# Modulation products in 512-column runs for each array quadrant, loaded one feature chunk at a time

## The chip, the cores and the metric

One core of one Trainium2 chip runs the whole program. The metric is the device time of one execution in microseconds: the median of the runs of a kernel, lower being better.

## What is computed

The program is one inference step of a two-layer hybrid backbone. Layer 0 has latent attention beside a convolution module, layer 1 a gated DeltaNet, and both end in a mixture of experts. Ahead of each half of a layer the tokens are normalised and modulated; the shifts, scales and gates come from one product of the conditioning vector with a 1024 x 6144 matrix for each layer. There are two conditioning vectors, one for the 128 context tokens and one for the 512 latent tokens.

```python
def modulation(cond, w, b):
    return (jax.nn.silu(cond) @ w + b)[:, None, :]

def modulate(h, shift, scale):
    return h * (1.0 + scale) + shift
```

All values are f32.

## The kernel before

**The product.** For each layer, `cond` (2 rows) times `w_mod` (1024 x 6144) is made on TensorE with `cond` as the stationary operand, so each matmul has 2 output rows. Four output quadrants, at partitions 0, 32, 64 and 96, are used side by side. `block_rows` (L306) makes one block of 512 columns: quadrant `j` takes 128 columns, over all eight chunks `k` of 128 features.

```python
for k in range(k0, k1):
    for j in range(4):
        c0 = (k - k0) * 512 + j * P
        m = pe.matmul(out[32 * j:32 * j + 2, :], cond[:, k, :], w[:, c0:c0 + P], start=(k == 0), stop=(k == KC - 1))
```

The first four blocks of layer 0 (the shift and scale ahead of the first mixer) are made at once in `mod_pe` (L320), from four loads of 2 MB. The other 20 are cut into 40 steps of half a block, each with a load of 1 MB in runs of 512 columns (`step_load`, L298; two buffers, so load `i` waits for step `i - 2`) and a `mod_step` (L335) that is put between other work of PE: ten between the gated products of the input stage, two behind the key/value products, four between the transposes of the query heads (`in0_pe`, L541), and 24 in the units of attention (`attn0_pe`, L879, list `step_at`). A unit is one head of one token tile.

**Queues.** All weights go over the SP queue (hardware descriptors), in the order in which they are written: `mod_sp` (L289), then `in0_sp` (L506). The residual rows X go over the POOL queue (software descriptors) in `load_pool` (L233), 2.5 MB in rows of 1024 values, followed there by small loads of gains and bias for the modulation rows. Both queues run on the same 16 DMA engines.

**Start.** `mod_pe` waits for X (`small_loaded`), then makes blocks 0 and 1, transposes normalised tiles 0 and 1, and makes blocks 2 and 3. ACT squares X in `norm0_act` (L405) once X is there, and then copies the column rows out of bank 6 (L413). DVE scales the tiles (L428) and adds bias and gains in `mod_columns` (L340). The latent products (L469) of PE need the modulated tiles; the gated products (L553) follow them.

**PSUM in the input stage.** Bank 7 collects raw rows of the steps, bank 3 and bank 4 the last of layer 0. The latent transposes use banks 0 and 1, 2 and 3, and 4 and 5; the query products 0 to 3; the key/value products 4 to 7; query heads 0 to 3, key heads all. Waits on `mod_raw` (ACT's copies of raw rows, L628) keep them apart.

**Finish.** POOL adds bias to the raw rows in `finish_rows` (L365), forms the scales (L374, L376), stores the rows in DRAM and later loads them broadcast. During attention DVE makes the convolution taps (L708) and the row maxima of the scores (L1024), ACT the exponentials (L973) and the copies of transposed probabilities (L985).

Of the kernel before, what the change touches and what calls it, by code (L numbers as in the profile page):

```python
# [25 lines left out]
NT = 5  # L26
# [86 lines left out]
def build_program(nc, I, O):  # L113
    with ExitStack() as ctx:
        def sb(name, shape, dt=F32):
# [7 lines left out]
                 "moe0_cleared": ("pad_stored", 32), "moe1_cleared": ("pad_stored", 96), "moe1_x0": ("pad_stored", 160), "moe1_x1": ("small_loaded", 48), "moe1_x2": ("mod_bias", 256),  # L123
# [6 lines left out]
                 "hd_cp": ("mod_vec_ev", 3), "hd_silu": ("cond_ready", 1), "hd_rk": ("in_hT_act", 10), "hd_knT": ("mod_raw", 6),  # L130
# [102 lines left out]
        def load_pool(pool):  # L233
# [7 lines left out]
            for l in range(2):  # L241
                load_chunk_gains(pool, l)
# [19 lines left out]
        gain_row = view(small, 400, 2, 256)  # L262
# [8 lines left out]
        def step_block(i):  # L271

            if i < MSTEP_IN0:
                return 0, 4 + i // 2, i % 2
            if i < MSTEP_COL:
                return 1, (i - MSTEP_IN0) // 2, i % 2
            return 1, 4 + (i - MSTEP_COL) // 2, i % 2

        def step_psum(i):

            l, b, half = step_block(i)
            n = b - 4
            if b < 4:
                return bank(7, P, b * P)
            if l == 0:
                return bank(7, P, n * P) if n < 4 else bank(3, P) if n == 4 else bank(4, P, (n - 5) * P)
            return bank(7, P, n % 3 * P)

        def mod_sp(sp):  # L289
            vec = lambda v, n: v.rearrange("o (k x) -> (o k) x", x=P)[0:n]  # L290
            for l in range(2):
                sp.dma_start(cvec[24 * l:24 * l + 16, :], vec(I["b_mod"][l:l + 1, 0:2 * D], 16)).then_inc(S("mod_vec"), 16)
                sp.dma_start(cvec[24 * l + 16:24 * l + 24, :], vec(I["g_norm"][l, 0:1], 8)).then_inc(S("mod_vec"), 16)
            w = I["w_mod"][0].rearrange("(k p) n -> p k n", p=P)
            for b in range(NCB):
                sp.dma_start(first_slot[b].rearrange("p (k n) -> p k n", k=KC), w[:, :, b * 512:(b + 1) * 512]).then_inc(S(f"mod_w{b}"), 16)

        def step_load(sp, i):  # L298
            l, b, half = step_block(i)
# [3 lines left out]
            sp.dma_start(step_slot(i).rearrange("p (k n) -> p k n", k=4),  # L303
                         w[:, 4 * half:4 * half + 4, b * 512:(b + 1) * 512]).then_inc(S(f"mod_step_w{i % 2}"), 16)
# [15 lines left out]
        def mod_pe(pe):  # L320
# [5 lines left out]
            for b in range(NCB):  # L326
# [4 lines left out]
                block_rows(pe, first_slot[b], bank(6, P, b * P), 0, KC).then_inc(S("mod_col_mm"), 1)  # L331
# [3 lines left out]
        def mod_step(pe, i):  # L335
            l, b, half = step_block(i)
            pe.wait_ge(S(f"mod_step_w{i % 2}"), 16 * (i // 2 + 1))
            block_rows(pe, step_slot(i), step_psum(i), 4 * half, 4 * half + 4).then_inc(S("mod_step_mm"), 1)

        def mod_columns(dve, l):  # L340

            dve.wait_ge(S("mod_vecT"), 2 + l)
            v = bank(7).rearrange("p (s b q r) -> p s b q r", s=2, b=2, q=4)[:, :, :, :, 0:2]
            b = cvecT[:, 24 * l:24 * l + 16].rearrange("p (s b q) -> p s b q", s=2, b=2)
            g = cvecT[:, 24 * l + 16:24 * l + 24].rearrange("p (b q) -> p b q", b=2)
            out = [mcol[:, l, s].rearrange("p (b q) c -> p b q c", b=2) for s in range(2)]
            dve.tensor_tensor(out[0], v[:, 0], rep(b[:, 0], 2, 3), ALU.add)
            dve.scalar_tensor_tensor(out=out[1], in0=v[:, 1], scalar=1.0, in1=rep(b[:, 1], 2, 3), op0=ALU.add, op1=ALU.add)
# [3 lines left out]
        def quadrant_rows(v, q):  # L352
            return v.rearrange("o (b q x) -> q o b x", q=4, x=P)[q]

        def load_chunk_bias(pool, l):
            for q in range(4):
                pool.dma_start(bias_row[32 * q:32 * q + 2, :].rearrange("c (b x) -> c b x", x=P),
                               quadrant_rows(I["b_mod"][l:l + 1, 2 * D:6 * D], q).to_broadcast([2, 8, P])).then_inc(S("mod_bias"), 16)

        def load_chunk_gains(pool, l):  # L360
            for q in range(4):
                pool.dma_start(gain_row[32 * q:32 * q + 2, l].rearrange("c (b x) -> c b x", x=P),
                               quadrant_rows(I["g_norm"][l, 1:2], q).to_broadcast([2, 2, P])).then_inc(S("mod_bias"), 16)

        def finish_rows(pool, l):  # L365

            pool.wait_ge(S("mod_bias"), 192 + 64 * l)
            pool.wait_ge(S("mod_raw"), 3 + 3 * l)
# [4 lines left out]
            scale = raw_row[:, 4 * P:6 * P]  # L373
            pool.tensor_scalar(scale, scale, 1.0, None, ALU.add)  # L374
            pool.drain()
            pool.tensor_tensor(scale, scale, gain_row[:, l], ALU.mult)  # L376
            pool.drain()
            for q in range(4):
                pool.dma_start(modd[l].rearrange("c (b q x) -> q c b x", q=4, x=P)[q],
                               raw_row[32 * q:32 * q + 2, :].rearrange("c (b x) -> c b x", x=P)).then_inc(S("mod_stored"), 16)  # L380
# [159 lines left out]

        def in0_pe(pe):  # L541
# [22 lines left out]
            for j in range(2):  # L564
                if j == 1:
                    pe.wait_ge(S("mod_raw"), 1)
                for t in range(NT):
                    m = pe.transpose(psum[:, j * 1024 + t * P:j * 1024 + (t + 1) * P], proj[:, t, j * P:(j + 1) * P], ident)
# [6 lines left out]
            for t in range(NT):  # L575
                b = 2 * (t % 2)
                if t >= 2:
                    pe.wait_ge(S("in0_q_ev"), t - 1)
                for half in range(2):
                    for k in range(2):  # L580
                        c0 = k * H * QK + half * 384
                        m = pe.matmul(bank(b + half, 384), cqT[:, k, tok(t)], ring[:, 0, c0:c0 + 384],
                                      start=(k == 0), stop=(k == 1))
                m.then_inc(S("in0_q_mm"), 1)
            for i in range(KVT):
                b = 4 + 2 * (i % 2)
# [4 lines left out]
                pe.matmul(bank(b), ckvT[:, tok(i)], ring[:, 0, 1536:2048], start=True, stop=True)  # L591
                m = pe.matmul(bank(b + 1), ckvT[:, tok(i)], ring[:, 0, 2048:2560], start=True, stop=True)
# [7 lines left out]
            for h in range(H):  # L600
                if h in late_steps:
                    mod_step(pe, MSTEP_IN0 - late_steps[h])
                if h >= 2:
                    pe.wait_ge(S("in0_qT"), h - 1)
                for t in range(NT):
                    c0 = (h % 2) * 1024 + t * P
# [5 lines left out]
            for h in range(H):  # L612
                if h == 2:
                    pe.wait_ge(S("mod_raw"), 3)
# [15 lines left out]
        def in0_act(act):  # L630
# [13 lines left out]
            raw_out(act, GAP_STEP, raw_row[:, 4 * P:5 * P], bank(3, P))  # L644
            act.copy(raw_row[:, 0:4 * P], bank(7)).then_inc(S("mod_raw"), 1)
            for j in range(2):
                act.wait_ge(S("in0_latT"), j + 1)
                act.mul(cqT[:, j, :], psum[:, j * 1024:j * 1024 + T], PRM("g_q_lat")[:, j:j + 1]).then_inc(S("in0_latT_ev"), 1)
# [3 lines left out]
            for t in range(NT):  # L652
                b = 2 * (t % 2)
                act.wait_ge(S("in0_q_mm"), t + 1)
                act.copy(qraw[:, t, :].rearrange("p (a b) -> p a b", a=2),
                         psum[:, b * 512:(b + 2) * 512].rearrange("p (a b) -> p a b", a=2)[:, :, 0:384]).then_inc(S("in0_q_ev"), 1)
# [7 lines left out]
            for i in range(KVT):  # L664
                b = 4 + 2 * (i % 2)
                if i == 1:
# [4 lines left out]
                         bank(b).rearrange("p (h d) -> p h d", h=H))  # L671
                act.copy(vall[:, i, :], bank(b + 1)).then_inc(S("in0_kv_ev"), 1)
# [7 lines left out]
            for h in range(H):  # L680
                act.wait_ge(S("in0_qkT"), h + 1)
                act.mul(qT[0:QK, h, :], psum[0:QK, (h % 2) * 1024:(h % 2) * 1024 + T], gain_col(0)).then_inc(S("in0_qT"), 1)
# [2088 lines left out]
```

## Time and profile before

| what | us |
|---|---|
| median of 3 runs | 1632.24 |
| lowest and highest run | 1630.11, 1633.37 |
| span of the profiled execution | 1625.3 |
| TensorE busy | 1466.2 (90%) |
| modulation steps of attention and input stage | up to 351 after the start |

Of the profiled execution the page has the span from the first to the last instruction, and no time beside it; the three runs lie 4.8 to 8.1 us above the span. Times in rows are microseconds from the start of the span; `xN` is the number of instructions that a row stands for; what stands in brackets behind a row is the idle time of the engine just before it and what ended it. PE is TensorE, SP the engine that issues most loads.

### The profile page before, as it was taken

To read this page: it belongs to the slowest core of one execution; us is meant where nothing else is said; L and a number is where in the kernel's file an instruction comes from. 1 tells how busy PE (TensorE), PEld (TensorE's weight loads), DVE (VectorE), ACT (ScalarE), POOL (GpSimd) and SP (SyncE) were. 2 spreads that over 40 slices of the span, in tenths; PEclk is the share of its full clock that TensorE was granted. 3 is DMA by queue.
4 is the path that set the end of the run, shared out by engine and by line. 5 is a ranking of instruction groups with operands and counts; after the bars stand their busy time and mean duration, and the time that the engine had idled before them with its cause. 6 is when DMAs were issued, how large, how long until landed. Compare 5 with 4: busy or idle time off the path is not lost.

```text
span 1625.3 us, 33987 instructions
## 1 busy us (share of the span) xinstructions
PE 1466.2 (90%) x14700; PEld 1041.6 (64%) x14700; DVE 814.1 (50%) x1573; ACT 477.5 (29%) x1066; POOL 201.1 (12%) x201
## 2 busy tenths in 40 slices
PE   3999889999999999788999988989988999999993
PEld 2555467774568888455766767767755445688882
DVE  1356775662544343344655665665653625443433
ACT  2200653430300000164554554555422203000000
POOL 2200020010121211111110110110100002222211
PEclk9999989999999999898999998999999999999997
DMA  9674275644299999532111021012010433899985
GB/s 347 249 271 138 79 240 168 225 148 166 93 315 336 350 337 293 141 90 60 29 56 44 23 63 44 22 45 76 5 58 26 168 134 106 279 342 338 345 261 168
DMA packets 165557, 271.28 MB, mean 167 GB/s; under 512 B 7504, under 2 KB 107088, under 8 KB 164768
## 3 DMA queue, kind: packets, MB, share of 16 engines
q1 hardware_dynamic: 149568, 206.29, 37.7%
q0 software_dynamic: 15840, 62.83, 13.3%
q8 instruction: 116, 1.90, 0.5%
q14 instruction: 33, 0.27, 0.1%
HBM read 240.06 MB, written 36.36 MB: 170 GB/s over the span
## 4 chain that ended last, share of the span: by engine, by line
PE 65%; DVE 10%; issue 5%; ACT 4%; DMA 2%; DVEq 2%; POOL 0%; POOLq 0%; ACTq 0%; SPq 0%; PEldq 0%
PE psum L1601 14%; PE psum L873 8%; PE psum L2037 8%; PE psum L1612 7%; PE psum L2099 4%; PE psum L908 3%; PE psum L2049 2%; PE psum L2592 2%; PE psum L1593 2%; PE psum L887 2%; PE psum L1323 2%; PE psum L311 2%; PE psum L898 1%; DVE modN L2409 1%; PE psum L2186 1%
## 5 line engine op out<-in xcount | busy, mean ns | idle before, releaser
L2037 PE MATMUL psum<-hT,ring 128*128 128x384 f32 (+1 forms) x736 | 244.0, 457 | 0.7 <-ACTq L212 0.7
L2037 PEld LDWEIGHTS psum<-hT,ring 128*128 128x128 f32 x736 | 129.6, 196 | 34.6 <-issue 2.7
L1601 PEld LDWEIGHTS psum<-arena,ring 128*128 128x128 f32 x1152 | 131.1, 192 | 12.0 <-issue 10.0
L1601 PE MATMUL psum<-arena,ring 128*128 128x128 f32 x1152 | 132.0, 276 | 4.4 <-DVE arena L1635 4.4
L1673 DVE TENSOR_TENSOR arena<-arena,psum 128x256 f32<-128x256 f32 x34 | 14.3, 421 | 211.6 <-PE psum L1601 211.6
L708 DVE SCALAR_TENSOR_TENSOR arena<-arena,params_sb 128x655 f32<-128x655 f32 x120 | 106.0, 910 | 4.8
L2099 PEld LDWEIGHTS psum<-arena 32*32 32x32 f32 x5120 | 55.4, 111 | 65.7 <-issue 38.4
L2099 PE MATMUL psum<-arena 32*32 32x32 f32 x5120 | 64.2, 200 | 27.7 <-issue 17.2
L1545 POOL DMA_INDIRECT ysum<-arena,small x34 | 53.9, 1584 | 285.4 <-DVE arena L1643 284.8
L1656 ACT ACTIVATE arena<-psum 128x256 f32<-128x256 f32 x34 | 13.0, 383 | 222.3 <-PE psum L1601 222.3
L553 PE MATMUL psum<-hT,ring 128*128 128x512 f32 (+1 forms) x256 | 72.1, 438 | 0.7 <-ACT modN L423 0.7
L873 PE MATMUL psum<-ring,hT 128*128 128x512 f32 x160 | 70.8, 597 | 1.2 <-ACTq L212 1.2
L873 PE MATMUL psum<-ring,arena 128*128 128x512 f32 x160 | 70.9, 597 | 1.0 <-ACTq L212 1.0
L1635 ACT COPY arena<-psum 128x512 f32<-128x512 f32 x34 | 19.9, 585 | 168.3 <-PE psum L1593 168.3
L1612 PE MATMUL psum<-ring,arena 128*128 128x512 f32 x144 | 65.0, 594 | 1.3 <-DVE arena L1673 1.3
L1601 PEld LDWEIGHTS psum<-arena,hT 128*128 128x128 f32 x512 | 58.4, 192 | 3.8 <-issue 3.8
L1601 PEld LDWEIGHTS psum<-arena 128*128 128x128 f32 x512 | 58.4, 192 | 3.8 <-issue 3.8
L1323 PE MATMUL psum<-consts_sb 128*128 128x512 f32 x108 | 52.4, 642 | 8.5 <-POOLq L212 8.5
L2572 POOL TENSOR_TENSOR arena<-arena,consts_sb 128x640 f32<-128x640 f32 x8 | 10.5, 1316 | 394.8 <-PE psum L2149 384.3
L1612 PE MATMUL psum<-modN,arena 128*128 128x512 f32 x128 | 57.8, 595 | 1.2 <-DVE arena L1673 1.2
L1601 PE MATMUL psum<-arena 128*128 128x128 f32 x512 | 58.5, 276 | 0.0
L1601 PE MATMUL psum<-arena,hT 128*128 128x128 f32 x512 | 58.5, 276 | 0.0
(467 smaller groups left out, 2641.6 us busy)
## 6 DMA issues: line engine op xcount, KB each, us to landing
ring<-in_w_mod SPq DMA_DIRECT2D x24, 1024.0 KB, 5.1
ring<-in_m_w_gate SPq DMA_DIRECT2D x18, 1024.0 KB, 13.2
ring<-in_m_w_up SPq DMA_DIRECT2D x18, 1024.0 KB, 17.2
ring<-in_m_w_down SPq DMA_DIRECT2D x18, 1024.0 KB, 14.7
arena<-in_w_mod SPq DMA_DIRECT2D x16, 1024.0 KB, 5.1
modN<-in_m_w_down SPq DMA_DIRECT2D x16, 1024.0 KB, 16.0
ring<-in_c_w_in SPq DMA_DIRECT2D x24, 512.0 KB, 6.1
arena<-in_m_w_gate SPq DMA_DIRECT2D x8, 1024.0 KB, 13.5
```

What stands on the lines that cost most here:

```text
L311: m = pe.matmul(out[32 * j:32 * j + 2, :], cond[:, k, :], w[:, c0:c0 + P], start=(k == 0), stop=(k == KC - 1))
L553: m = pe.matmul(out, ring[:, s, c0:c0 + P], hT[:, k, o:o + n], start=(k == 0), stop=(k == KC - 1))
L708: m = dve.scalar_tensor_tensor(out=acc[:, fc, :], in0=src, scalar=conv_w(fc, k), in1=acc[:, fc, :], op0=ALU.mult, op1=ALU.add)
L873: m = pe.matmul(out_bank(l, n), lhs[:, k, tok(t)], ring[:, OUT_SLOT[l][nb], k * 512:(k + 1) * 512], start=(k == 0), stop=(k == KC - 1))
L887: m = pe.matmul(bank(b, n0), qT[0:QK, h, tok(qt)], kT[0:QK, h, k0 * P:k0 * P + n0], start=True, stop=True)
L908: m = pe.matmul(bank(6, VD, h * VD), PTs[u % 2][:, tok(j)], vall[:, k0 + j, h * VD:(h + 1) * VD], start=(j == 0), stop=(j == nk - 1))
L1323: pe.matmul(bank(4), ident, consts[:, 0:512], start=True, stop=True)
L1545: pool.indirect_dma_start(out=ysum[l], out_offset=bass.IndirectOffsetOnAxis(ap=idx, axis=0), in_=yb[q], in_offset=None, compute_op=ALU.add ...
L1601: m = pe.matmul(bank((2, 4)[half] + (1, 3)[half] * q, P, f * P), gu_slot[s][:, c0:c0 + P], xgT[:, q, k, :], start=(k == 0), stop=(k == KC ...
L1612: m = pe.matmul(bank(5 + nb), hidT[:, q, k, :], dn_slot[s][:, k * D + nb * 512:k * D + nb * 512 + 512], start=(k == 0), stop=(k == 1))
L2037: m = pe.matmul(bank(un % 2, w), ring[:, s, c0k:c0k + P], hT[:, k, o:o + w], start=(k == 0), stop=(k == KC - 1))
L2099: m = pe.matmul(bank(b, 32, 32 * i)[QD(q), :], lhs(5 * g + i, q), rhs(5 * g + i, q), start=True, stop=True)
```

## The change

A block becomes 2048 columns: each quadrant takes 512 columns, and a step takes one chunk of 128 features of it. A step load is still 1 MB, and a first load 2 MB, now in runs of 2048 columns (8 KB) in place of 512 (2 KB). A step has 4 products of 512 columns in place of 16 of 128. The rows of a chunk lie in another order, so the small loads, `mod_columns` and `finish_rows` follow it. In the input stage the raw rows need only bank 7 and bank 3, so latent transposes, query products, key/value products and query heads move to other banks, with other waits. In attention the steps stand in units 8 to 15, 19 to 26 and 28 to 35, and two of the output transposes in other units.

```diff
-            if i < MSTEP_IN0:
-                return 0, 4 + i // 2, i % 2
-            if i < MSTEP_COL:
-                return 1, (i - MSTEP_IN0) // 2, i % 2
-            return 1, 4 + (i - MSTEP_COL) // 2, i % 2
+                return 0, 1 + i // KC, i % KC
+            return 1, (i - MSTEP_IN0) // KC, i % KC
...
-                sp.dma_start(first_slot[b].rearrange("p (k n) -> p k n", k=KC), w[:, :, b * 512:(b + 1) * 512])
+                sp.dma_start(first_slot[b].rearrange("p (k n) -> p k n", k=2), w[:, 2 * b:2 * b + 2, 0:2 * D])
...
-            sp.dma_start(step_slot(i).rearrange("p (k n) -> p k n", k=4),
-                         w[:, 4 * half:4 * half + 4, b * 512:(b + 1) * 512])
+            sp.dma_start(step_slot(i), w[:, k, 2 * D * part:2 * D * (part + 1)])
...
-                    c0 = (k - k0) * 512 + j * P
-                    m = pe.matmul(out[32 * j:32 * j + 2, :], cond[:, k, :], w[:, c0:c0 + P], start=(k == 0), stop=(k == KC - 1))
+                    c0 = (k - k0) * 2 * D + j * 512
+                    m = pe.matmul(out[32 * j:32 * j + 2, :], cond[:, k, :], w[:, c0:c0 + 512], start=(k == 0), stop=(k == KC - 1))
...
-            dve.scalar_tensor_tensor(out=out[1], in0=v[:, 1], scalar=1.0, in1=rep(b[:, 1], 2, 3), op0=ALU.add, op1=ALU.add)
+            for q in range(2):
+                dve.scalar_tensor_tensor(out=out[1][:, q], in0=v[:, 1, q], scalar=1.0, in1=rep(b[:, 1, q], 2, 2), op0=ALU.add, op1=ALU.add)
...
-            scale = raw_row[:, 4 * P:6 * P]
+            scale = raw_row[0:64, 512:1024]
             pool.tensor_scalar(scale, scale, 1.0, None, ALU.add)
-            pool.tensor_tensor(scale, scale, gain_row[:, l], ALU.mult)
+            pool.tensor_tensor(scale, scale, gain_row[0:64, :], ALU.mult)
             pool.drain()
+            if l == 0:
+                load_chunk_gains(pool, 1)
...
+        lat_psum = lambda j, t: psum[:, t * P:(t + 1) * P] if j == 0 else bank(2, P, t * P) if t < 4 else bank(6, P)
+        q_banks = lambda t: ((0, 1), (2, 4))[t % 2]
+        kv_banks = lambda i: ((5, 6), (2, 4))[i % 2]
...
-                if j == 1:
-                    pe.wait_ge(S("mod_raw"), 1)
...
                 if i == 1:
-                    pe.wait_ge(S("mod_raw"), 2)
+                    pe.wait_ge(S("in0_q_ev"), NT)
...
+                if h == 1:
+                    pe.wait_ge(S("in0_kv_ev"), KVT)
...
-                if h == 2:
-                    pe.wait_ge(S("mod_raw"), 3)
+                if h == 1:
+                    pe.wait_ge(S("mod_raw"), 2)
...
-                act.mul(cqT[:, j, :], psum[:, j * 1024:j * 1024 + T], PRM("g_q_lat")[:, j:j + 1])
+                if j == 0:
+                    m = act.mul(cqT[:, 0, :], psum[:, 0:T], PRM("g_q_lat")[:, 0:1])
+                else:
+                    act.mul(cqT[:, 1, 0:4 * P], bank(2), PRM("g_q_lat")[:, 1:2])
+                    m = act.mul(cqT[:, 1, 4 * P:T], bank(6, P), PRM("g_q_lat")[:, 1:2])
...
-        OUT_AT = {17: 0, 18: 1, 25: 2, 33: 3}
+        OUT_AT = {17: 0, 18: 1, 27: 2, 36: 3}
...
-            step_at = [*range(8, 16), *range(19, 25), *range(27, 33), *range(35, 39)]
+            step_at = [*range(8, 16), *range(19, 27), *range(28, 36)]
```

## Rows read from the trace of the kernel before

**Rows 1.** The page's first line.
```profile
span 1625.3 us, 33987 instructions
```

**Rows 2.** Source view of L311: count, duration in ns (min/median/max), first and last start.
```profile
L311 PE MATMUL psum<-ring,small x960: 270/273/418, 18.0 to 351.0; 128*2 128x128 f32 x192
...
L311 PE MATMUL psum<-arena,small x576: 270/273/422, 35.2 to 207.9; 128*2 128x128 f32 x192
```

**Rows 3.** Timeline of the start: start, duration, engine, line, operation, count [idle before].
```profile
17.67 1.06 ACT L407 ACTIVATE junk<-resid 128x1024 f32<-128x1024 f32 x1 [14.12 <-DMA resid<-in_x_sample]
...
17.95 3.49 PE L311 MATMUL psum<-ring,small 128*2 128x128 f32 x64
...
26.55 1.97 PE L460 MATMUL psum<-consts_sb,hbuf 128*128 128x128 f32 x16 [2.45 <-DVE hbuf L428]
...
29.23 1.93 PE L311 MATMUL psum<-ring,small 128*2 128x128 f32 x64 [0.72 <-DMA ring<-in_w_mod]
...
35.16 3.42 PE L311 MATMUL psum<-arena,small 128*2 128x128 f32 x64 [4.00 <-DMA arena<-in_w_mod]
...
38.66 0.58 ACT L413 COPY arena<-psum 128x512 f32<-128x512 f32 x1 [13.24 <-PE psum L311]
...
42.13 7.29 PE L469 MATMUL psum<-ring,hT 128*128 128x416 f32 x16 [2.18 <-ACT hT L401]
```

**Rows 4.** DMA view, 7 to 16 us: queue, packets, MB, share of 16 engines.
```profile
q0 software_dynamic: 606, 2.42, 67.5%
q1 hardware_dynamic: 610, 1.22, 35.8%
```

**Rows 5.** Timeline of the gated products, 100 to 106 us.
```profile
104.48 1.05 PE L311 MATMUL psum<-arena,small 128*2 128x128 f32 x32 [2.62 <-DMA arena<-in_w_mod]
```

**Rows 6.** Chain of waits, 85 to 217 us: start, duration, what.
```profile
190.95 4.99 DMA arena<-in_w_mod
...
202.05 5.06 DMA arena<-in_w_mod
```

**Rows 7.** Chain of waits, 330 to 357 us.
```profile
334.32 1.06 PE psum L908 x10
...
337.02 1.06 PE psum L908 x10
...
340.70 1.26 PE psum L908 x10
...
344.58 1.26 PE psum L908 x10
...
350.27 0.98 PE psum L311 x32
351.26 1.26 PE psum L908 x10
```

**Rows 8.** DMA view, 381.3 to 386.6 us.
```profile
DMA packets 433, 2.20 MB, mean 415 GB/s; under 512 B 40, under 2 KB 182, under 8 KB 182
...
q0 software_dynamic: 281, 2.06, 95.0%
```

**Rows 9.** The page's groups: busy us, mean ns, idle before.
```profile
L873 PE MATMUL psum<-ring,hT 128*128 128x512 f32 x160 | 70.8, 597 | 1.2 <-ACTq L212 1.2
```

**Rows 10.** Timeline of the input stage, ACT.
```profile
161.24 1.48 ACT L648 ACTIVATE arena<-psum,params_sb 128x640 f32<-128x640 f32 x2 [1.22 <-PE psum L568]
```

**Rows 11.** Timeline, 214.5 to 234 us, POOL and DVE.
```profile
214.70 2.34 POOL L369 TENSOR_TENSOR modG<-modG 128x1024 f32<-128x1024 f32 x1 [126.81 <-ACTq L212]
...
215.45 2.29 DVE L708 SCALAR_TENSOR_TENSOR arena<-arena,params_sb 128x655 f32<-128x655 f32 x1
...
218.03 0.90 DVE L708 SCALAR_TENSOR_TENSOR arena<-arena,params_sb 128x655 f32<-128x655 f32 x1
...
220.13 1.54 POOL L374 TENSOR_SCALAR modG<-modG 128x256 f32<-128x256 f32 x1
```

**Rows 12.** Timeline of unit 38, ACT.
```profile
350.31 0.69 ACT L985 COPY hbuf<-psum 128x640 f32<-128x640 f32 x1 [1.06 <-PE psum L898]
```

More of the change, by code:

```diff
@@ L240, in load_pool @@
             pool.drain()
-            for l in range(2):
-                load_chunk_gains(pool, l)
+            load_chunk_gains(pool, 0)
             load_chunk_bias(pool, 0)
@@ L261, in build_program @@
         raw_row = modG_flat[:, 1024:2048]
-        gain_row = view(small, 400, 2, 256)
+        gain_row = view(small, 400, 512)
         MSTEP = 40
@@ L295, in mod_sp @@
             for b in range(NCB):
-                sp.dma_start(first_slot[b].rearrange("p (k n) -> p k n", k=KC), w[:, :, b * 512:(b + 1) * 512]).then_inc(S(f"mod_w{b}"), 16)
+                sp.dma_start(first_slot[b].rearrange("p (k n) -> p k n", k=2), w[:, 2 * b:2 * b + 2, 0:2 * D]).then_inc(S(f"mod_w{b}"), 16)
         def step_load(sp, i):
-            l, b, half = step_block(i)
+            l, part, k = step_block(i)
             if i >= 2:
@@ L302, in step_load @@
             w = I["w_mod"][l].rearrange("(k p) n -> p k n", p=P)
-            sp.dma_start(step_slot(i).rearrange("p (k n) -> p k n", k=4),
-                         w[:, 4 * half:4 * half + 4, b * 512:(b + 1) * 512]).then_inc(S(f"mod_step_w{i % 2}"), 16)
+            sp.dma_start(step_slot(i), w[:, k, 2 * D * part:2 * D * (part + 1)]).then_inc(S(f"mod_step_w{i % 2}"), 16)
         def block_rows(pe, w, out, k0, k1):
@@ L335, in mod_step @@
         def mod_step(pe, i):
-            l, b, half = step_block(i)
+            l, part, k = step_block(i)
             pe.wait_ge(S(f"mod_step_w{i % 2}"), 16 * (i // 2 + 1))
-            block_rows(pe, step_slot(i), step_psum(i), 4 * half, 4 * half + 4).then_inc(S("mod_step_mm"), 1)
+            block_rows(pe, step_slot(i), step_psum(i), k, k + 1).then_inc(S("mod_step_mm"), 1)
         def mod_columns(dve, l):
             dve.wait_ge(S("mod_vecT"), 2 + l)
-            v = bank(7).rearrange("p (s b q r) -> p s b q r", s=2, b=2, q=4)[:, :, :, :, 0:2]
@@ L344, in mod_columns @@
-            b = cvecT[:, 24 * l:24 * l + 16].rearrange("p (s b q) -> p s b q", s=2, b=2)
-            g = cvecT[:, 24 * l + 16:24 * l + 24].rearrange("p (b q) -> p b q", b=2)
-            out = [mcol[:, l, s].rearrange("p (b q) c -> p b q c", b=2) for s in range(2)]
+            v = bank(7).rearrange("p (b s q r) -> p s q b r", b=4, s=2, q=2)[:, :, :, :, 0:2]
+            b = cvecT[:, 24 * l:24 * l + 16].rearrange("p (s q b) -> p s q b", s=2, q=2)
+            g = cvecT[:, 24 * l + 16:24 * l + 24].rearrange("p (q b) -> p q b", q=2)
@@ L347, in mod_columns @@
+            out = [mcol[:, l, s].rearrange("p (q b) c -> p q b c", q=2) for s in range(2)]
             dve.tensor_tensor(out[0], v[:, 0], rep(b[:, 0], 2, 3), ALU.add)
-            dve.scalar_tensor_tensor(out=out[1], in0=v[:, 1], scalar=1.0, in1=rep(b[:, 1], 2, 3), op0=ALU.add, op1=ALU.add)
+            for q in range(2):
+                dve.scalar_tensor_tensor(out=out[1][:, q], in0=v[:, 1, q], scalar=1.0, in1=rep(b[:, 1, q], 2, 2), op0=ALU.add, op1=ALU.add)
             dve.drain()
             dve.tensor_tensor(out[1], out[1], rep(g, 2, 3), ALU.mult).then_inc(S("mod_col"), 1)
-        def quadrant_rows(v, q):
-            return v.rearrange("o (b q x) -> q o b x", q=4, x=P)[q]
@@ L581, in in0_pe @@
                         c0 = k * H * QK + half * 384
-                        m = pe.matmul(bank(b + half, 384), cqT[:, k, tok(t)], ring[:, 0, c0:c0 + 384],
+                        m = pe.matmul(bank(q_banks(t)[half], 384), cqT[:, k, tok(t)], ring[:, 0, c0:c0 + 384],
                                       start=(k == 0), stop=(k == 1))
@@ L664, in in0_act @@
             for i in range(KVT):
-                b = 4 + 2 * (i % 2)
+                b0, b1 = kv_banks(i)
                 if i == 1:
@@ L670, in in0_act @@
                 act.copy(kraw[:, i, :].rearrange("p (h d) -> p h d", h=H)[:, :, 0:NOPE],
-                         bank(b).rearrange("p (h d) -> p h d", h=H))
-                act.copy(vall[:, i, :], bank(b + 1)).then_inc(S("in0_kv_ev"), 1)
+                         bank(b0).rearrange("p (h d) -> p h d", h=H))
+                act.copy(vall[:, i, :], bank(b1)).then_inc(S("in0_kv_ev"), 1)
                 act.wait_ge(S("in0_sq_used"), n - 1)
```

69 lines of the change are left out of this document (29 added, 40 removed).

## The prediction

> **What bounds the kernel now.** I read the head of the page first: a span of 1625.3 us, with the three timed runs 4.8 to 8.1 us above it [rows 1]. The page gives no time of its own for the profiled execution, so the sum below is made against the span, and its difference is put on the median of 1632.24 us. All that changes lies in the first 360 us; behind that the kernel is the same.
>
> Then the source view of the product line: 768 products are 1536 MATMULs of 128 columns, two for each f32 product [rows 2]. The timeline of the start shows the first bound: ACT begins only when the residual rows X have landed, the transposes of the normalised tiles follow 8.9 us later, and product block 3 waits a further 4.0 us for its weights; the copy of the column rows starts at 38.66 and the first latent product at 42.13 [rows 3]. From there PE runs nearly without a gap to the gated products, so what the start loses or gains goes on to the end. The DMA view of 7 to 16 us shows why X is as early as it is: the software queue (X, 4 KB packets) and the hardware queue (weights, 2 KB packets) sent 606 and 610 packets, one for one [rows 4]. Later PE waits for three step loads [rows 5, 6], and in attention each modulation step stands in the chain of waits on PE [rows 7].
>
> **The change part by part.**
>
> *Longer runs at the start.* In 9 us with 16 DMA engines the 4 KB packets took 0.675 x 9 x 16 / 606 = 160 ns, the 2 KB packets 0.358 x 9 x 16 / 610 = 84.5 ns [rows 4]. The change makes the weight packets 8 KB. The nearest row is a stretch in which 251 packets of 8 KB or more (433 less 182) filled the software queue: 0.95 x 5.3 x 16 / 251 = 321 ns [rows 8]. The other bound is four 2 KB packets, 338 ns. I take 321: same size, same direction, only the other queue. X is 2560 KB, 640 packets, 40 for each engine. If queues still alternate packet by packet, each of the 40 now waits for 321 ns in place of 84.5: 40 x 0.237 = 9.5 us later. The weights have enough to do this: 8 MB are 64 packets for each engine, and about 9 go before X begins. So X lands at 27.2 in place of 17.7 us.
>
> What is queued behind X: ACT's five squares, then DVE's scaling, then PE. PE's order is blocks 0 and 1, tiles 0 and 1, blocks 2 and 3. Blocks 0 and 1 fit into the 8.9 us until the tiles are ready. The tiles start at 26.55 + 9.5 = 36.0 and end at 38.0; blocks 2 and 3 have 64 MATMULs of 128 columns each today, 16 of 512 after, the same columns: 1.93 us each, as a block that ran at full pace [rows 3]. The copy starts at 38.0 + 3.9 = 41.9 in place of 38.66: **+3.2 us**. Block 3 no longer waits: 64 packets of weights and 40 of X need 64 x 0.321 + 40 x 0.160 = 27 us from about 4 us on, so the last weights land about 32 us, well before 39.9. The input projection's loads then follow on the same SP queue, earlier than today, and do not bind. Bounds: X at today's time and weights early gives -3 us; block 2 and 3 at half the clock, as block 0 (3.49 against 1.93 [rows 3]), gives +6.
>
> *Products at full pace.* A 512-column f32 MATMUL on the whole array takes 70.8 / 160 = 0.442 us [rows 9]. A step takes 0.98 us in the chain [rows 7]: 32 MATMULs would take 32 x 0.442 / 4 = 3.5 us one after another, so all four quadrants overlap today. With 8 MATMULs of 512 columns there are two rounds of four: 0.884 us of columns before as after. **0**, between -0.1 and +0.1 us a step; over the 38 steps outside unit 38 and the last wait at most 3.8 us either way. What sets the time is columns, and they are the same; the instructions lie beside them.
>
> *Step loads.* One MB is 32 packets of 2 KB for each engine, 2.70 us, or 8 of 8 KB, 2.57 us. The rest of the 5.06 us to the landing [rows 6] is latency and stays. Three waits are on the path (one in the gated products, two late in the input stage): 3 x -0.13 = **-0.4 us**, between 0 and -1.5.
> By the Trainium skill (DMA: Bandwidth & Descriptors, Specifications) transfers reach line rate from 512 B on, so runs of 8 KB would be no faster for each byte than runs of 2 KB. By it an 8 KB packet costs 338 ns, this term is 0 and X comes another 0.7 us later: the sum below would be +5.7 in place of +4.6. The trace has 24.2 against 25.5 GB/s for each engine [rows 4, 8], so a small gain is there and the measurement decides.
>
> *Evacuations and waits in the input stage.* The second latent group is evacuated in two pieces, bank 2 and bank 6. Two 640-column pieces take 1.48 us [rows 10]; 512 and 128 columns in place of 640 add one start, 0.2 us, and PE's first query product waits for it: **+0.2 us** (0 to 0.4). The removed wait ahead of the second group hides nothing, since the copies it waited for end before those transposes. The first wait of the key/value products on the last query evacuation is met when they get there: the evacuation ends as the first pair of products runs. The wait for the last key/value evacuation ahead of query head 1 is met too, because PE already waits for DVE's rotation by then. The wait of key head 1 on the raw rows comes one head earlier: ACT's 512-column copy (0.58, as the copy at 38.66 [rows 3]) against one head of transposes of nearly the same length: **+0.1 us** (0 to 0.6). Behind it stand the remaining key heads, for which ACT and DVE wait. DVE's extra instruction in the column step is **+0.1 us** (0 to 0.2) in layer 0; the one in layer 1 lies beside PE's work.
>
> *POOL.* The scale operations go from 256 to 512 columns. Today the first add holds POOL for 2.34 us, and a DVE tap that took 0.90 us elsewhere in this stretch takes 2.29 beside it [rows 11]. The scale took 1.54; twice the columns add up to 1.5 us for it and as much for the product with the gains, during which a tap can be held and the row maxima queued behind it on DVE. ACT's exponential waits for those, then PE. Two units are buffered, so I take **+0.4 us** (0 to 2). The gain loads moved behind them sit on POOL's queue, ahead of the store; the next reader of the store comes only at unit 15, about 30 us later, which hides it. Layer 1's finish comes three units earlier, beside work.
>
> *Attention.* 24 steps before and after. A unit without a step takes 337.02 - 334.32 = 2.70 us, one with a step 344.58 - 340.70 = 3.88: 1.18 us for each step, on the path [rows 7]. But the last step, in unit 38, fills a gap in which PE would wait for ACT's copy of the probabilities: that copy starts at 350.31 and takes 0.69, the next product at 351.26 [rows 7, 12]. So only some 0.2 us of that step is seen today. The change moves it to a unit where it is fully seen: 1.18 - 0.2 = **+1.0 us** (0 to 1.2).
>
> Sum: 3.2 + 0 - 0.4 + 0.2 + 0.1 + 0.1 + 0.4 + 1.0 = +4.6, so 1636.8 us.
>
> **The rivals.** *X is not held up (other side).* The queues could share by bytes, or an 8 KB run could go out as 4 KB packets. Then X waits 160 in place of 84.5 ns for each packet, 3.0 us in all, or less; tiles end at 31.5, the weights land at about 32, block 3 ends at 35.5: -3.1 at the start, with +1.4 for the other terms -1.7, 1630.5 us. It decides if X lands before about 24 us, since then tiles and last blocks beat today's copy. Against it: the one for one count [rows 4], though at 2 and 4 KB only. *Clock.* The pause of PE ahead of the tiles grows from 2.45 to about 3.5 us; block 3 came after a pause of 4.0 and took 3.42 in place of 1.93 [rows 3]. If the granted clock falls from 2.4 to 1.2 GHz there, tiles and one block take 3 us more: 1639.8. *Quadrants lose overlap.* The two MATMULs of a product stand behind one another on one quadrant; if a later quadrant cannot start before the second half, a step takes up to 5 x 0.442 = 2.2 us, +1.2 for 40 steps, 1680. Against it: full overlap today at the same order [rows 2, 7]. *The small terms are smaller:* the start as forecast, the loads -0.4, the rest at their lower ends of 0: +2.8, 1635.0.
>
> **How the numbers follow.** A measurement of this kernel tells about 0.2% from no change, 3.3 us. X held up, sum as above: 0.48, nearly all slower. Small terms smaller: 0.14, same. X not held up: 0.22, three quarters same, a quarter faster. Clock: 0.11, slower. Quadrants: 0.03, slower. Rest, earlier gains I do not see: 0.02, faster. Slower 0.57 (some of the first case lies within the bound), same 0.35, faster 0.08. The range goes from just under the first rival, 1630.3, to 1640.5, the clock case and one unit of the POOL bound; outside stay the quadrants and the ends.
>
> **What would show it.** Right: X's landing near 27 us, the first latent product near 45, step loads at 4.9 us, products 8 to a step in 0.97 us, unit 38 without a step no shorter than 2.6 us. Wrong: X at 17 to 21 us, or a step that is not 0.9 to 1.1 us long.

## The result, and the profile after

| what | before | after |
|---|---|---|
| median of 20 runs, us | 1630.91 | 1636.68 |
| ratio, 95% interval | | 1.0029 (1.0017 to 1.0042) |
| span of the profiled execution, us | 1625.3 | 1637.1 |

The change makes the kernel slower by 0.29%: 0.0029 x 1630.91 = 4.7 us, between 2.8 and 6.8. The forecast was +4.6 us. One of the twenty runs of the changed kernel took 1947.73 us at a granted clock of 0.74, and the ratio leaves it out. The two spans differ by 11.8 us, more than the runs do: one execution differs from the next by several microseconds, and the longer ones have the lower granted clock (of 35 runs of the kernel before on one chip the shortest, 1623.05 us, has 0.972, the longest, 1640.08 us, 0.958). Of the 11.8 us, 3.1 lie behind the last output transposes (1637.1 - 364.98 against 1625.3 - 356.29), where the two kernels are alike. So a difference is taken below from the ratio of the runs, or from a stretch that several profiles show alike.

First the DMA view of the changed kernel from 7 to 16 us: queue, packets, MB, share of 16 engines [before: rows 4].

```profile
q1 hardware_dynamic: 326, 2.54, 67.1%
q0 software_dynamic: 321, 1.25, 34.0%
```

The queues still send one for one, 326 against 321, though one kind of packet is now 8 KB and the other 4 KB. A weight packet takes 0.671 x 9 x 16 / 326 = 296 ns, where I took 321. Before, 606 packets of X went out in these 9 us; now 321 do.

The timeline of the start of the changed kernel: start, duration, engine, line, operation, count, idle before [before: rows 3].

```profile
26.69 1.06 ACT L397 ACTIVATE junk<-resid 128x1024 f32<-128x1024 f32 x1 [23.08 <-DMA resid<-in_x_sample]
...
26.98 6.29 PE L301 MATMUL psum<-ring,small 128*2 128x512 f32 x32
...
35.58 3.48 PE L450 MATMUL psum<-consts_sb,hbuf 128*128 128x128 f32 x16 [2.30 <-DVE hbuf L418]
...
38.98 2.00 PE L301 MATMUL psum<-ring,small 128*2 128x512 f32 x16
...
40.82 1.89 PE L301 MATMUL psum<-arena,small 128*2 128x512 f32 x16
...
42.78 0.59 ACT L403 COPY arena<-psum 128x512 f32<-128x512 f32 x1 [8.34 <-PE psum L301]
...
46.33 7.39 PE L459 MATMUL psum<-ring,hT 128*128 128x416 f32 x16 [2.25 <-ACT hT L391]
```

X lands at 26.7 in place of 17.7, the tiles follow 8.9 us later as before, and blocks 2 and 3 run one behind the other with no wait for weights. The first latent product stands at 46.33 in place of 42.13. The tiles took 3.48 us in place of 1.97: PE ran part of them at 1.2 GHz. The windows view of 35 to 39 us has a granted clock of 0.61 (after the window's length the columns are the busy time of PE, weight load, DVE, ACT and POOL, then the clock, the DMA share and GB/s):

```profile
35.00:39.00 4.00, 3.42 (x19) 3.09 (x22) 1.94 (x3) 0.00 (x0) 0.00 (x0) 0.61 1.05 388
```

The products themselves, from the source view of the line [before: rows 2], in ns (min, median, max):

```profile
L301 PE MATMUL psum<-arena,small x144: 591/592/1061, 40.8 to 210.4; 128*2 128x512 f32 x144
```

A quarter of the MATMULs, each of four times the columns; a step takes 0.97 us in the chain, where it took 0.98 [rows 7]. All four quadrants still overlap.

Last the chain of waits of the changed kernel at the end of attention, its value products of units 36 and 39 and POOL's timeline there, and the same add of POOL in the kernel before.

```profile
347.44 0.90 DVE arena L704
...
348.41 2.99 DVE arena L704
...
352.23 0.90 DVE arena L704
...
353.20 1.78 DVE arena L704
...
357.27 2.39 PE psum L904 x10
```

```profile
350.62 1.23 PE L904 MATMUL psum<-modN,hbuf 128*128 128x64 f32 x10
...
361.51 2.40 PE L904 MATMUL psum<-modN,junk 128*128 128x64 f32 x10 [0.78 <-ACT junk L980]
```

```profile
348.34 2.36 POOL L357 TENSOR_TENSOR modG<-modG 128x1024 f32<-128x1024 f32 x1 [115.17 <-ACT modG L620]
351.38 1.48 POOL L362 TENSOR_SCALAR modG<-modG 64x512 f32<-64x512 f32 x1 [0.68 <-issue]
353.02 1.26 POOL L364 TENSOR_TENSOR modG<-modG,small 64x512 f32<-64x512 f32 x1 [0.16 <-issue]
```

```profile
351.93 2.34 POOL L369 TENSOR_TENSOR modG<-modG 128x1024 f32<-128x1024 f32 x1 [122.23 <-ACT modG L628]
```

This stall is new, and the prediction did not have it. The finish of layer 1 now begins at 348.34, while DVE still has taps to make. The tap beside POOL's add takes 2.99 us in place of 0.90, the one beside POOL's product with the gains (353.02) 1.78; each ends 0.70 us behind POOL's instruction. The tap that begins beside the scale (351.38), at 352.23, keeps its 0.90. The row maxima are queued behind them on DVE, ACT's exponentials wait for those, and PE waits and then runs at the lower clock (2.39 us for products that took 1.26 [rows 7]). Before the change the same add began at 351.93, behind the last tap, which ended at 349.33. From the fourth output transposes to the last ones (350.18 to 364.98) the changed kernel takes 14.8 us; undisturbed it is 10.8, as the experiments show. What the held taps cost is seen in units 36 to 38: from the value products of unit 36 to those of unit 39 it is 10.89 us here (350.62 to 361.51) and 7.94 undisturbed.

### The profile page after: what moved, and what is told of

The parts are those of the page before. It is cut to its first block, busy times and chain, and to the rows that moved or that the text cites. A ratio compares the mean times of both kernels' runs of the same rounds, so it can differ in the third digit from the quotient of the medians.

```text
span 1637.1 us, 31678 instructions
## 1 busy us (share of the span) xinstructions
PE 1473.8 (90%) x13548; PEld 1016.4 (62%) x13548; DVE 818.6 (50%) x1575; ACT 478.1 (29%) x1065; POOL 200.3 (12%) x197
## 3 DMA queue, kind: packets, MB, share of 16 engines
q0 software_dynamic: 15712, 62.82, 13.2%
## 4 chain that ended last, share of the span: by engine, by line
PE 66%; DVE 9%; issue 5%; ACT 3%; DMA 2%; DVEq 1%; POOL 0%; POOLq 0%; ACTq 0%; SPq 0%; PEldq 0%
PE psum L1595 14%; PE psum L869 8%; PE psum L2031 8%; PE psum L1606 7%; PE psum L2093 4%; PE psum L904 3%; PE psum L2043 2%; PE psum L1317 2%; PE psum L2586 2%; PE psum L883 2%; PE psum L1587 2%; PE psum L301 1%; PE psum L894 1%; DVE modN L2403 1%; PE psum L2180 1%
## 5 line engine op out<-in xcount | busy, mean ns | idle before, releaser
L2031 PEld LDWEIGHTS psum<-hT,ring 128*128 128x128 f32 x736 | 128.8, 195 | 34.3 <-issue 1.7
L1667 DVE TENSOR_TENSOR arena<-arena,psum 128x256 f32<-128x256 f32 x34 | 14.3, 421 | 211.6 <-PE psum L1595 211.6
L704 DVE SCALAR_TENSOR_TENSOR arena<-arena,params_sb 128x655 f32<-128x655 f32 x120 | 109.9, 942 | 4.8
L547 PEld LDWEIGHTS psum<-hT,ring 128*128 128x128 f32 x256 | 38.3, 191 | 37.2 <-issue 37.2
```

The source lines that it names most:

```text
L547: m = pe.matmul(out, ring[:, s, c0:c0 + P], hT[:, k, o:o + n], start=(k == 0), stop=(k == KC - 1))
L704: m = dve.scalar_tensor_tensor(out=acc[:, fc, :], in0=src, scalar=conv_w(fc, k), in1=acc[:, fc, :], op0=ALU.mult, op1=ALU.add)
L2031: m = pe.matmul(bank(un % 2, w), ring[:, s, c0k:c0k + P], hT[:, k, o:o + w], start=(k == 0), stop=(k == KC - 1))
```

## The experiments

All ratios are to the kernel before, from runs on the same chip; in the text "the changed kernel" has 1.0029 or, in the run here, 1.0019. The diffs are shortened: `...` stands for what is left out, and the semaphore counts and waits that change with an edit are not shown.

**The changed kernel again.**

> The changed kernel once more, unaltered, for a second profile beside the other three. Theory: the loss has two places, the start (X lands 9 us later, first latent product 4.2 us later) and the end of attention (POOL's finish of layer 1 holds DVE's taps in units 36 to 38, the last output transposes 8.7 us later than before). Then both stand in this profile too: X at 26 to 27.5 us, the first latent product at 45.5 to 47, the last output transposes at 363 to 366, and the time is 4 to 7 us over the kernel before. Rival: the end of attention was a mishap of one execution; then the last output transposes come at 359 to 361.

Ratio 1.0019 (0.9997 to 1.0042), 3.1 us, less than the expected 4 to 7. X at 26.5, the first latent product at 46.22, both as expected, and here too the tiles ran at the lower clock (3.63 us). The last output transposes came at 366.62, but not for the reason given: the stretch from the fourth to the last took only 11.85 us. POOL, DVE and PE (timeline) met in another phase:

```profile
352.94 2.91 POOL L357 TENSOR_TENSOR modG<-modG 128x1024 f32<-128x1024 f32 x1 [117.08 <-ACT modG L620]
356.52 1.62 POOL L362 TENSOR_SCALAR modG<-modG 64x512 f32<-64x512 f32 x1 [0.68 <-issue]
```

```profile
351.76 1.87 DVE L704 SCALAR_TENSOR_TENSOR arena<-arena,params_sb 128x655 f32<-128x655 f32 x2
...
355.89 2.06 DVE L704 SCALAR_TENSOR_TENSOR arena<-arena,params_sb 128x655 f32<-128x655 f32 x2
```

```profile
355.22 1.23 PE L904 MATMUL psum<-modN,hbuf 128*128 128x64 f32 x10
...
363.16 2.40 PE L904 MATMUL psum<-modN,junk 128*128 128x64 f32 x10 [0.78 <-ACT junk L980]
```

Now POOL's add began inside a tap and was itself stretched, to 2.91; the next two taps, behind it, took 2.06 together. Units 36 to 38 lost nothing: from 355.22 to 363.16 is 7.94 us. The 1.1 us over the undisturbed 10.8 lie in the last unit, whose products took 2.40 us at the lower clock. So what the held taps cost is a matter of phase. The rest of the delay at 366.62 came earlier. The first score products were 2.7 us later than in the profile above (220.13 against 217.48): in the gated products PE waited 3.32 us for a step load in place of 2.23, and the granted clock from 100 to 130 us was 0.94 in place of 1.00. And from the first to the second output transposes it was 5.87 us in place of 3.84, as PE stayed longer at the lower clock behind a pause that the kernel before has too.

**2 KB packets at the start alone.**

```diff
-  sp.dma_start(first_slot[b]..., w[:, 2 * b:2 * b + 2, 0:2 * D])
+  for c in range(4):
+      sp.dma_start(first_slot[b]...[:, :, 512 * c:512 * (c + 1)], w[:, 2 * b:2 * b + 2, 512 * c:512 * (c + 1)])
```

> The changed kernel with each of the four first weight loads cut into four loads of 512 columns, so that their packets are 2 KB again while the products, the banks and the steps stay. Theory (X waits behind longer packets, one for one): X lands at 17.5 to 19 us in place of 26.7, the first latent product starts at 42 to 43.5 in place of 46.3, the time falls by 3 to 4.5 us against the changed kernel. Rival (products or their order make the start later): X early, but the first latent product still after 45, and the time falls by less than 1.5 us.

Ratio 1.0002 (0.9977 to 1.0027), 0.0017 or 2.8 us under the changed kernel beside it, just short of the expected 3. Timeline of its start:

```profile
16.77 1.06 ACT L399 ACTIVATE junk<-resid 128x1024 f32<-128x1024 f32 x1 [13.05 <-DMA resid<-in_x_sample]
...
33.92 3.29 PE L303 MATMUL psum<-arena,small 128*2 128x512 f32 x16 [3.54 <-DMA arena<-in_w_mod]
...
37.26 0.59 ACT L405 COPY arena<-psum 128x512 f32<-128x512 f32 x1 [12.74 <-PE psum L303]
...
40.80 7.52 PE L461 MATMUL psum<-ring,hT 128*128 128x416 f32 x16 [2.25 <-ACT hT L393]
```

X lands at 16.8, and the bound of the start is once more the last weights, at 33.9. The products are those of the changed kernel, so the length of the packets alone makes X late. The first latent product is even 1.3 us earlier than before the change, since the last weights came at 33.92 in place of 35.16 [rows 3]. A likely reason, not tried by itself: POOL's queue sends fewer small packets there (881 in place of 1062 packets from 4 to 36 us).

**POOL's finish of layer 1 held until the last tap.**

```diff
+ pool.wait_ge(S("cv_done"), 1)
  finish_rows(pool, 1)
```

> The changed kernel with POOL's finish of layer 1 held until DVE has made its last tap. Theory (POOL's adds and scales stretch DVE's taps of units 36 to 38 from 0.9 to 1.8 and 3.0 us, and PE waits for the row maxima behind them and falls to the lower clock): all taps there take 0.9 us, the last output transposes come at 359.5 to 361.5 in place of 365.0, the time falls by 3 to 5 us. Rival (units 36 to 39 have no step to fill PE's gaps, so they wait with or without POOL): the last output transposes still come after 363.5, the time falls by less than 1.5 us.

Ratio 1.0010 (0.9981 to 1.0038): 0.0009 or 1.5 us under the changed kernel, in the medians 3.2; the time alone does not tell. The timeline does (POOL, DVE, PE):

```profile
354.72 2.35 POOL L357 TENSOR_TENSOR modG<-modG 128x1024 f32<-128x1024 f32 x1 [121.01 <-DVE arena L704]
```

```profile
350.54 1.88 DVE L704 SCALAR_TENSOR_TENSOR arena<-arena,params_sb 128x655 f32<-128x655 f32 x2
```

```profile
349.87 1.23 PE L904 MATMUL psum<-modN,hbuf 128*128 128x64 f32 x10
...
357.81 1.33 PE L904 MATMUL psum<-modN,junk 128*128 128x64 f32 x10 [0.78 <-ACT junk L980]
```

Two taps take 1.88 us, from the fourth to the last output transposes it is 10.77 us, and units 36 to 38 take 7.94 (349.87 to 357.81). Five profiles without the hold and with the steps where the change put them have 14.8 (the changed kernel), 11.9 (again), 13.5 (2 KB packets), 10.8 (X first, below) and 13.2 (step loads cut, below) from the fourth to the last transposes: a loss of 4.0, 1.1, 2.7, 0 and 2.4 us, in the mean 2.0. Only part of it is shown to be POOL's. Units 36 to 38 lose 2.95, 0, 1.67, 0 and 1.36 us, in the mean 1.2: in the three that lose, the add begins just ahead of a tap, which then ends 0.70 us behind it; in the other two it begins inside one. (In the changed kernel 1.1 us of the 2.95 are products at the lower clock behind the wait, 2.39 us in place of 1.33.) The remaining 1.1 us in four of the five is the last unit at the lower clock, and as that comes without held taps too (the run above, and one with the hold below), it is not shown to be POOL's. The rival, that the units without a step wait with or without POOL, is out.

**Both edits.**

> Both edits, 2 KB packets at the start and the held finish. Theory: the two are apart in time and add up: 6 to 9 us under the changed kernel, within 3 us of the kernel before or under it. Rival (there is a third place of about 3 us or more, or later stages take back what the start wins): the sum of the two single gains is missed by over 2.5 us.

Ratio 0.9972 (0.9948 to 0.9996), 0.0047 or 7.7 us under the changed kernel. The medians add up within 2 us (9.1 against 4.1 and 3.2); the ratios are 3.4 us apart from the sum, so by them the rival's condition is met, but each has an interval of some 4 us to either side and neither reading is settled. One part is seen: block 3 took 1.90 us here and 3.29 in the run with the packets alone, the clock once more. The end of attention (timeline) has the hold and still some loss:

```profile
344.69 1.23 PE L906 MATMUL psum<-modN,hbuf 128*128 128x64 f32 x10
...
352.63 2.02 PE L906 MATMUL psum<-modN,junk 128*128 128x64 f32 x10 [0.78 <-ACT junk L982]
```

Units 36 to 38 take 7.94 us as with the hold alone, but the last unit's products 2.02 us in place of 1.33, and from the fourth to the last output transposes it is 11.46. With these two edits the changed kernel is under the kernel before.

**X ahead of the weights, on the SP queue.**

```diff
- pool.dma_start(X[:, 0, :], ...); pool.dma_start(X[:, 1:NT, :], ...)
  def mod_sp(sp):
+     sp.dma_start(X[:, 0, :], ...); sp.dma_start(X[:, 1:NT, :], ...)
```

> The changed kernel with the two loads of X moved from the POOL queue to the SP queue, ahead of the four weight loads, so that no weight packet stands between X's packets. Theory (order on the 16 engines decides, not the 8 KB packets as such): X lands at 10.5 to 12 us in place of 26.7, the tiles are ready at 19.5 to 21, the last weights land at 31.5 to 33.5, the copy of the column rows starts at 33.8 to 36 in place of 42.8, and the time falls by 6 to 9 us. Rival (the weights are late by as much as X is early): the copy starts after 38, the time falls by less than 4 us.

Ratio 0.9973 (0.9951 to 0.9995): 7.5 us under the changed kernel by 1.0019, 9.1 by 1.0029. Timeline of the start, and the DMA view from 12 to 28 us:

```profile
15.69 3.59 PE L303 MATMUL psum<-ring,small 128*2 128x512 f32 x16 [4.70 <-DMA ring<-in_w_mod]
...
30.64 2.74 PE L303 MATMUL psum<-arena,small 128*2 128x512 f32 x16 [2.42 <-DMA arena<-in_w_mod]
33.42 0.59 ACT L405 COPY arena<-psum 128x512 f32<-128x512 f32 x1 [15.04 <-PE psum L303]
```

```profile
DMA packets 1042, 6.61 MB, mean 413 GB/s; under 512 B 228, under 2 KB 228, under 8 KB 240
```

X is there at 10.7, and the last weights at 30.6, 0.9 us ahead of the expected stretch. The 8 KB packets are no loss as such; what cost was that X took turns with them.

**The same edit in the kernel before.** The diff is the same; packets of 2 KB, products of 128 columns and steps stay.

> The kernel before with the two loads of X ahead of its weight loads on the SP queue, weight packets 2 KB as they were. Theory (with X out of the way the start is bound by the last weights, and longer packets then help): X lands at 10.5 to 12 us, the last weights between 31.5 and 33.5 against 30.6 in the changed kernel with the same edit, the first latent product at 38.5 to 41 (42.1 before, 37.4 there), and the time falls by 1 to 4 us, ratio 0.9975 to 0.9995. Rival (the length of the packets is nothing without a second queue): last weights at 30.4 to 31, first latent product as there, ratio under 0.9975.

Ratio 0.9998 (0.9974 to 1.0022), just over the expected stretch, and the last weights 0.3 us behind theirs. Timeline, and the DMA view from 12 to 28 us:

```profile
33.84 3.23 PE L313 MATMUL psum<-arena,small 128*2 128x128 f32 x64 [3.51 <-DMA arena<-in_w_mod]
...
40.61 7.84 PE L472 MATMUL psum<-ring,hT 128*128 128x416 f32 x13 [2.18 <-ACT hT L403]
```

```profile
DMA packets 3288, 5.92 MB, mean 370 GB/s; under 512 B 408, under 2 KB 424, under 8 KB 3287
```

The same loads in one queue: 370 GB/s with 2 KB packets, 413 with 8 KB, and the last weights 3.2 us apart (33.84, 30.64). POOL's queue sends 384 small packets beside them here and 192 there, so this is not the length alone; from 19 to 28 us, with 34 and none of these, it is 376 and 420 GB/s. At these rates the 8 MB of weights would take 22.3 and 20.0 us, an estimate by which 2.3 of the 3.2 us are the length. With X out of the way the ratios make the change worth 0.9973 - 0.9998 = -0.0025, some 4 us faster, but with intervals of 0.0022 on each that alone is not shown; the trace shows where it would come from, a first latent product at 37.42 in place of 40.61.

**The last eight steps in units 31 to 38.** The fourth output transpose goes to unit 39.

```diff
- OUT_AT = {17: 0, 18: 1, 27: 2, 36: 3}; step_at = [..., *range(28, 36)]
+ OUT_AT = {17: 0, 18: 1, 27: 2, 39: 3}; step_at = [..., *range(31, 39)]
```

> The changed kernel with the last eight steps in units 31 to 38 in place of 28 to 35 and the fourth output transpose in unit 39, so that the last step lies in unit 38 and the finish of layer 1 begins behind the last taps, as before the change. Theory (two losses there: a step that was hidden in unit 38, some 1 us, and POOL beside the taps, 3 to 4 us where it hits): units 36 to 38 take 3.9 us with a step, the taps 0.9 us, the last output transposes come at 359 to 361 when the start is that of the changed kernel, and the time falls by 3.5 to 5.5 us, 0.5 to 1.5 more than by holding the finish alone (3.2). Rival (the fourth output transpose and its copy in unit 39 now stand on the path ahead of the last products): no more than 3 us.

Ratio 1.0010 (0.9986 to 1.0034), the same as with the held finish; by time, 1.5 to 3.1 us under the changed kernel, the expected 3.5 to 5.5 us were missed and the rival's condition is met, though the interval has some 4 us to either side. Chain of waits at the end of attention:

```profile
352.68 0.97 PE psum L301 x8
353.65 1.26 PE psum L904 x10
354.91 0.55 PE psum L894 x5
355.46 0.97 PE psum L301 x8
356.44 1.26 PE psum L904 x10
```

From 353.65 to 356.44, with the step in unit 38, is 2.79 us; with the finish held and no step there the unit is 2.58. So the step costs 0.2 us there and 1.16 (3.86 less 2.70) elsewhere: the +1.0 of the prediction. The first score products to the last output transposes take 140.8 us here, 147.5 in the changed kernel, 142.2 with the held finish, 141.7 before. In the trace the gain is there, then; why the runs show no more of it stays open.

**X first with the late steps.**

> Both: X ahead of the weights on the SP queue and the last steps in units 31 to 38. Theory: the two add up, 10 to 14 us under the changed kernel, 5 to 9 us under the kernel before (ratio 0.994 to 0.997). Rival (later stages give some of it back): less than 8 us under the changed kernel.

Ratio 0.9963 (0.9937 to 0.9989), 10.8 us under the 1.0029 of the changed kernel, 9.1 under 1.0019. The ratio is as expected, but it cannot be told from that of X first alone (0.9973).

**Step loads in 2 KB packets.**

```diff
- sp.dma_start(step_slot(i), w[:, k, 2 * D * part:2 * D * (part + 1)])
+ for c in range(4): sp.dma_start(step_slot(i)[:, 512 * c:512 * (c + 1)], ...)
```

> The changed kernel with each step load cut into four loads of 512 columns, 2 KB packets again, the products as they are. Prediction's term (8 KB packets save 0.13 us for each of three waits): the two late landings of the input stage stay between 5.0 and 5.5 us from issue, the time moves by 0 to 1 us, not measurable. Rival (longer packets shorten the waits by more, which would explain the 1.3 us gained there): landings 5.5 us or more, the time 1.5 to 4 us longer.

Ratio 1.0048 (1.0028 to 1.0068), 3 to 5 us longer than the changed kernel, as the rival had it. But the landings stayed within 5.0 to 5.5 us, and the chain of waits names another cause:

```profile
193.93 0.33 SPq L295
...
194.30 0.43 SPq L295
...
194.77 0.44 SPq L295
...
195.25 5.12 DMA arena<-in_w_mod
```

The three more issues take 1.3 us ahead of the last one, here and at the other late wait of the input stage (205.70 to 207.02). The wait in the gated products, 3.06 us, lies between the 2.23 and 3.32 of the two unaltered profiles. The edit measured issue time; what the length of packets does to a step load was not tried by itself.

**The best of them.** X first, late steps, and the last first load split in two loads of 1 MB with a wait each; then X first with the held finish; then X first, held finish and split.

> The changed kernel with X first, the last steps in units 31 to 38, and the last first load (chunks 6 and 7) as two loads of 1 MB with a wait each, so that only one chunk of products stands behind the last landing. Theory: the copy of the column rows starts at 32.2 to 32.8 in place of 33.4 to 33.6, and the time is 0.5 to 1.5 us under the version without the split (ratio 0.9963), no more than can just be told. Rival: the pause before the last chunk lets the clock fall, the copy starts no earlier.

> The changed kernel with X first and POOL's finish of layer 1 held behind the last tap, the steps where the change put them. Theory: as X first with the late steps but for the one exposed step, ratio 0.9960 to 0.9975; no tap over 1.1 us in units 36 to 38. Rival (the held finish makes the gate rows late for the output products): the residual adds behind the output products wait for the gate load, ratio over 0.998.

> The changed kernel with X first, the held finish and the split last load. Theory: the start of the version with late steps and split (first latent product at 35 to 36) and the attention of the version with the held finish; ratio 0.992 to 0.995, the fastest or level with the two. Rival (a ready start meets the next wait, the step loads or the input projection's): no better than either, ratio 0.995 or more.

Ratios 0.9947 (0.9921 to 0.9973), 0.9948 (0.9919 to 0.9976) and 0.9959 (0.9940 to 0.9977): all under both kernels, and not to be told from one another. The second came out under its expected stretch, the third over it. The split does what it should (timeline):

```profile
30.68 1.04 PE L305 MATMUL psum<-arena,small 128*2 128x512 f32 x8 [1.50 <-DMA arena<-in_w_mod]
31.79 0.59 ACT L412 COPY arena<-psum 128x512 f32<-128x512 f32 x1 [13.54 <-PE psum L305]
```

The copy starts at 31.79 in place of 33.42, the first latent product at 35.34. That the third version is not the sum of its parts speaks for its rival, but the spread of single executions would be enough too; it stays open.

## Why the prediction was right, and where not

*X waits behind longer packets, one for one.* Right, and shown by the count of packets and by the run that changed their length and left products, banks and steps. X at 27.2 was forecast, 26.7 measured; a packet took 296 ns, not 321. The Trainium skill (DMA: Bandwidth & Descriptors, Specifications) has full line rate from 512 B on, by which an 8 KB packet would cost, as an estimate, four times 84.5 [rows 4], 338 ns. The measured 296, and 413 against 370 GB/s in one queue, do not agree: longer packets are faster here, and the measurement decides.

*The start, +3.2.* Five profiles with this start put the first latent product at 46.33, 46.22, 44.64, 44.73 and 44.63, so +4.2, +4.1, +2.5, +2.6 and +2.5 against the 42.13 before [rows 3]: +3.2 in the mean. That this is the forecast to the tenth is luck: where the tiles ran at full clock the start cost +2.5, as X came 0.5 us ahead of its forecast, and the rival *clock* made up the rest in part of the profiles (tiles at half the clock in two of the five, 1.5 us more).

*Products, 0.* Right: 0.97 for 0.98 us.

*Step loads, -0.4.* Not shown. The landings of the changed kernel on the path were 4.94 and 5.22 us against 4.99 and 5.06 [rows 6]. The third of the three waits does not fit the term at all: the load in the gated products landed 14.3 us after its issue before, 13.9 after.

*Evacuations, banks and waits, +0.4 together.* Too small to see. From the first latent product to the first score product it took 172.5 us before, and 169.7 to 175.9 in eleven profiles after with the same step loads: single executions differ by more than the terms.

*POOL in layer 0, +0.4.* The taps are held, but nothing of it is seen on PE. The tap beside the product with the gains took 1.55 us in the changed kernel and 1.66 in the run with the held finish, against 0.89 before. The unit that meets it took 2.67 in the first, but 2.20 in the second and 2.22 before. That difference goes with the clock: over the 10 us that begin some 9.5 us behind the first score product, the six profiles of all fourteen with 2.20 to 2.22 us have a granted clock of 0.74 to 0.76, the eight with 2.52 to 2.67 us one of 0.50 to 0.70.

*The last step, +1.0.* Right: 1.16 less 0.2 us, as the late steps show.

*"Layer 1's finish comes three units earlier, beside work."* This step failed. I costed it at nothing by naming PE's work as cover, and did not ask what DVE does there, though the rows of layer 0 showed a tap beside this very add at 2.29 us [rows 11]. In units 36 to 38 it cost 0 to 2.95 us, 1.2 in the mean of five profiles; up to the last output transposes the loss is 0 to 4.0, 2.0 in the mean, but the part in the last unit is not shown to be POOL's. The Trainium skill (SBUF — State Buffer, SBUF: two separate sides) has DVE and GpSimd share one port pair as a lock, for a DVE instruction with two SBUF inputs against a GpSimd one that reads SBUF: whichever begins first holds it to its end. The add agrees: in the changed kernel it began at 348.34, 0.07 us ahead of the tap, ended at 350.70, and the tap ended 0.70 us later; in the second execution it began inside a tap and took 0.57 us longer than 2.34. The product with the gains agrees too: the tap at 353.20 ended 0.70 us behind it. The scale, which has one tensor as input, does not: the tap beside it took 0.90 us in the changed kernel and 1.09 in the second execution, which is no full block.

With the measured terms the sum is 3.2 + 1.0 + 1.2 = 5.4 us, 6.2 with the whole loss at the end of attention, against 4.7 (2.8 to 6.8) from the runs. So the nearness of 4.6 is partly luck: a term of 1.2 to 2.0 us was missing, the small terms of +0.8 and -0.4 were not found, and the start is 3.2 only with the clock's part.

## What to carry to other kernels

Where two DMA queues share the engines and take turns packet by packet, the length of one queue's packets sets the other's pace: put what is needed first into the same queue ahead of the bulk, and only then make the bulk's packets long. The change that started its latent products 3.2 us later than the kernel before (mean of five profiles) starts them 3.2 us earlier when both kernels have that one edit (37.42 against 40.61). When work is moved on an engine that is off the path, look at every engine that it runs beside in the new place, not only at the one that sets the end.

## What was not expected of the hardware

Packets of 8 KB moved 413 GB/s in one queue, those of 2 KB 370, in the same 16 us of the same loads (420 and 376 from 19 to 28 us, with hardly a small load beside them). When POOL's add of 1024 columns meets DVE's taps, either can be the one that waits: the tap took 2.99 us beside an add of 2.36 in one execution, and the add took 2.91 where it began inside a tap in another. And a shorter pause did not keep the clock here: the tiles ran at 1.2 GHz after a pause of PE of 2.30 and of 2.40 us (blocks 0 and 1 before it 6.29 and 6.20 us long), and at 2.4 GHz after 3.04 us (blocks 5.56 us).
